# Modulation rows turned by VectorE's 32x32 transpose, and unread TensorE products during the expert routing

## The edit

The copy of a block's result becomes a VectorE transpose of 32x32 blocks, for all 24 blocks. The products behind it then have `pick` (now 128x32) as the stationary side and move only the two used columns of each 32x32 block: four products with 8 columns, or two with 16 columns for blocks 6 to 9, in place of four or eight that load 128x128 or 128x64 of the row as weights. ScalarE's copies in the even mixer go. In each expert layer TensorE gets 15 more products of 128x512 (3, 3, 3 and 6, each batch released by one search for the largest values), written to a PSUM bank that nothing reads.

```diff
-        self.pick = M.take("pick", 8)[:, 0:2]
+        self.pick = M.take("pick", 32)
...
-        v.tensor_reduce(S.pick, S.ident.rearrange("p (j c) -> p c j", j=4)[:, 0:2, :], AX, ALU.add).then_inc(*E.up("mod_dve", "pick"))
+        v.tensor_reduce(S.pick, S.ident.rearrange("p (j c) -> p c j", j=4), AX, ALU.add).then_inc(*E.up("mod_dve", "pick"))
...
     def pe_sums(self, e, n):
...
-        if blk in self.SECOND:
-            h = HALF[blk % 2]
-            for k in range(8):
-                ins = e.matmul(ps[h, 2 * k:2 * k + 2], every8(row, k), S.pick, start=True, stop=True, skip_group_check=True)
-        else:
-            for q in range(4):
-                ins = e.matmul(ps[:, 2 * q:2 * q + 2], row[:, 128 * q:128 * q + 128], S.pick, start=True, stop=True, skip_group_check=True)
+        second, p0, nk, na = self.form(n)
+        ps, row = S.B.of("mod", n), S.PR[:, n % 2, :].rearrange("p (k a r) -> p a k r", k=nk, a=na)
+        for a in range(na):
+            p = p0 + 32 * a
+            ins = e.matmul(ps[p:p + 32, 0:2 * nk], S.pick, row[:, a, :, 0:2], start=True, stop=True, skip_group_check=True)
+        ins.then_inc(*E.up("mod_pe", "turned", n))
+
+    def form(self, n):
+
         blk = self.blocks[n][1]
+        return (True, 64 * (blk % 2), 8, 2) if blk in self.SECOND else (False, 0, 4, 4)
+
+    def dve_row(self, v, w, n):
+        S, E = self.S, self.S.E
+        second = self.form(n)[0]
+        w.wait_ge(E.at("mod_pe", "product", n), E.at("mod_pe", "turned", n - 2) if n > 1 else None)
+        ps = S.B.of("mod", n)
+        v.transpose(S.PR[:, n % 2, :], ps.rearrange("p (c k) -> p k c", k=8) if second else ps).then_inc(*E.up("mod_dve", "row", n))
...
     def dve_block(self, v, w, i, blk):
...
-        w.wait_ge(E.at("mod_pe", "product", n), E.at("mod_pe", "turned", n - 2) if n > 1 else None)
-        v.tensor_copy(S.PR[:, n % 2, :], S.B.of("mod", n)).then_inc(*E.up("mod_dve", "row", n))
+        self.dve_row(v, w, n)
         self.dve_column(v, w, n)
...
-                w.wait_ge(E.at("mod_act", "row", n))
+                w.wait_ge(E.at("mod_dve", "row", n))
                 self.pe_sums(e, n)
...
     def dve_rest(self, v, w):
         rest = self.rest()
         for at in range(len(rest) + 1):
+            if at < len(rest):
+                self.dve_row(v, w, rest[at][0])
             if at:
                 self.dve_column(v, w, rest[at - 1][0])
             yield
...
     def act_rest(self, a, w):
         S, E = self.S, self.S.E
-        for n, _ in self.rest():
-            w.wait_ge(E.at("mod_pe", "product", n), E.at("mod_pe", "turned", n - 2))
-            a.activation(S.PR[:, n % 2, :], S.B.of("mod", n), ACT.Copy).then_inc(*E.up("mod_act", "row", n))
+        for _ in self.rest():
             yield
...
         ins.then_inc(*E.up("moe_pe", "aff", i))
+
+        for q in range(4):
+            self.pe_idle(e, w, i, q, 6 if q == 3 else 3, E.at("moe_dve", "max8", i, q))
         ps, free = B.take((4,), ("tokens", i), ("moe_dve", "pick", i, 1))
...
+    def pe_idle(self, e, w, i, q, n, ready):
+        S, E, B = self.S, self.S.E, self.S.B
+        ps, free = B.take((5,), ("idle", i, q), ("moe_pe", "idle", i, q))
+        w.wait_ge(*(E.at(*f) for f in free), ready, E.at("moe_act", "xh", i, 1))
+        for _ in range(n):
+            ins = e.matmul(ps, self.XH[:, 0, 0:128], self.XH[:, 1, 0:512], start=True, stop=True, skip_group_check=True)
+        ins.then_inc(*E.up("moe_pe", "idle", i, q))
```

More of the change, by code:

```diff
@@ L792, in pe_sums @@
         S, E = self.S, self.S.E
-        blk = self.blocks[n][1]
-        ps, row = S.B.of("mod", n), S.PR[:, n % 2, :]
-        if blk in self.SECOND:
-            h = HALF[blk % 2]
-            for k in range(8):
-                ins = e.matmul(ps[h, 2 * k:2 * k + 2], every8(row, k), S.pick, start=True, stop=True, skip_group_check=True)
-        else:
-            for q in range(4):
-                ins = e.matmul(ps[:, 2 * q:2 * q + 2], row[:, 128 * q:128 * q + 128], S.pick, start=True, stop=True, skip_group_check=True)
-        ins.then_inc(*E.up("mod_pe", "turned", n))
+        second, p0, nk, na = self.form(n)
[5 more added lines that the diff above has]
+    def form(self, n):
+        blk = self.blocks[n][1]
+        return (True, 64 * (blk % 2), 8, 2) if blk in self.SECOND else (False, 0, 4, 4)
[5 more added lines that the diff above has]
+        v.transpose(S.PR[:, n % 2, :], ps.rearrange("p (c k) -> p k c", k=8) if second else ps).then_inc(*E.up("mod_dve", "row", n))
     def dve_column(self, v, w, n):
```

## The program it belongs to

```python
def adaln(cond, w, b):
    m = jax.nn.silu(cond) @ w + b            # w: 1024 x 6144 for each layer
    return m.reshape(cond.shape[:-1] + (1, 6, D_MODEL))

def ec_moe(h, w_router, w_gate, w_up, w_down):
    cap = max(1, EC_FACTOR * n // N_EXPERTS)   # 2 * 256 // 16 = 32 tokens for each of 16 experts
    aff = jax.nn.softmax(jnp.einsum('bnd,de->bne', h, w_router).astype(jnp.float32), axis=-1)
    gate, idx = lax.top_k(jnp.swapaxes(aff, 1, 2), cap)
    xs = jax.vmap(lambda hb, ib: hb[ib])(h, idx)
    a = jax.nn.silu(jnp.einsum('becd,edf->becf', xs, w_gate)) * jnp.einsum('becd,edf->becf', xs, w_up)
    out = jnp.einsum('becf,efd->becd', a, w_down) * gate[..., None].astype(h.dtype)
    ...
```

## The kernel as it stood

| what | value |
|---|---|
| time, median of 3 runs | 2610.5 us (2608.54 to 2612.28) |
| the profiled execution: its time, its span | 2618.52 us, 2616.7 us |
| TensorE, VectorE, ScalarE busy, share of the span | 82%, 35%, 29% |
| chain that ended last: TensorE, DMA, VectorE | 57%, 31%, 6% |
| product of a modulation block (line 786), 20 blocks of the even mixer | 40.2 us busy |
| eight row products from 346.03 us, first layer (line 253) | 3.79 us |
| eight row products from 877.73 us, second layer (line 253) | 3.80 us |
| first expert's gate and up products from 885.03 us, second layer (line 1855) | 7.11 us |
| DMA between 345 and 353 us, and between 865 and 885 us | 0 GB/s |

### One profiled run, no edit

How to read it: one execution, slowest core, us unless ns; L and a number is a source line. 1 busy time by engine, 2 the same in 40 slices (tenths; PEclk the granted TensorE clock), 3 DMA queues, 4 the chain that set the end, 5 groups by cost and what they waited for, 6 DMA issues and landing times.

```text
span 2616.7 us, 36289 instructions
## 1 busy us (share of the span) xinstructions
PE 2158.0 (82%) x16402; PEld 1551.3 (59%) x16402; DVE 903.7 (35%) x1305; ACT 753.5 (29%) x1145; POOL 104.3 (4%) x140
## 2 busy tenths in 40 slices
PE   5999976666668766666679988687999999998999
PEld 3766642222224522222259977676997997976997
DVE  3644340000002400000044444455545444445543
ACT  3434210000001200000044443235445444355542
POOL 2100000000000000000001000000110110000010
PEclk8999987888789888888889998898999999999999
DMA  7369679999999499999976441212555555544542
GB/s 273 125 224 356 244 336 425 426 427 428 427 427 403 189 427 428 428 428 428 428 251 194 177 164 61 83 59 97 178 180 176 184 185 192 181 159 140 178 159 110
DMA packets 200027, 679.30 MB, mean 260 GB/s; under 512 B 7952, under 2 KB 101296, under 8 KB 175552
## 3 DMA queue, kind: packets, MB, share of 16 engines
q1 hardware_dynamic: 195328, 664.49, 65.5%
q0 software_dynamic: 2496, 7.24, 0.8%
q10 hardware_dynamic: 2048, 5.24, 0.5%
HBM read 675.90 MB, written 1.05 MB: 259 GB/s over the span
## 4 chain that ended last, share of the span: by engine, by line
PE 57%; DMA 31%; DVE 6%; ACT 4%; issue 1%; SPq 1%; DVEq 0%; ACTq 0%
PE ps L253 42%; DMA ring<-in_w_exp_gate 10%; DMA ring<-in_w_exp_down 10%; DMA ring<-in_w_exp_up 9%; PE ps L1855 2%; PE ps L2564 2%; PE ps L786 2%; DVE ring_r L683 1%; ACT ring_r L674 1%; PE ps L616 1%; PE ps L1870 1%; DMA ring<-in_w_mod 1%; ACT seam_SQ L486 1%; PE ps L625 1%; PE ps L626 1%
## 5 line engine op out<-in xcount | busy, mean ns | idle before, releaser
L253 PE MATMUL ps<-HH,ring_r 128*128 128x256 f32 x2720 | 544.0, 285 | 17.2 <-ACT dif_KT L3039 7.8
L253 PEld LDWEIGHTS ps<-HH,ring_r 128*128 128x128 f32 x2720 | 442.1, 192 | 21.1 <-ACT dif_KT L3039 8.1
L1855 PE MATMUL ps<-ring,XS 128*32 128x256 f32 x4096 | 291.2, 436 | 155.8 <-DMA ring<-in_w_exp_gate 113.0
L683 DVE TENSOR_TENSOR ring_r<-ring,ring_r 128x2048 fp32r<-128x2048 f32 (+2 forms) x152 | 326.1, 2186 | 200.2 <-ACT ring_r L674 200.1
L1855 PEld LDWEIGHTS ps<-ring,XS 128*32 128x32 f32 x4096 | 137.4, 122 | 336.7 <-DMA ring<-in_w_exp_gate 166.7
L253 PE MATMUL ps<-HL,ring_r 128*128 128x256 f32 x1136 | 322.9, 284 | 0.0
L674 ACT ACTIVATE ring_r<-ring 128x2048 fp32r<-128x2048 f32 (+2 forms) x152 | 268.7, 1819 | 168.4 <-PE ps L253 95.6
L1870 PE MATMUL ps<-ring,AT 128*32 128x512 f32 x960 | 162.3, 813 | 136.6 <-DMA ring<-in_w_exp_down 133.9
L2079 ACT ACTIVATE SG<-ps 128x256 f32<-128x256 f32 x32 | 12.3, 383 | 818.8 <-PE ps L1855 807.7
L253 PEld LDWEIGHTS ps<-HL,ring_r 128*128 128x128 f32 x1136 | 218.6, 192 | 0.7 <-issue 0.5
L1970 DVE TENSOR_TENSOR AA<-SG,ps 128x256 f32<-128x256 f32 x32 | 13.5, 421 | 516.0 <-PE ps L1855 516.0
(11 more groups left out here) (535 smaller groups left out, 2908.0 us busy)
## 6 DMA issues: line engine op xcount, KB each, us to landing
ring<-in_w_exp_gate SPq DMA_DIRECT2D x64, 2048.0 KB, 36.2
ring<-in_w_exp_up SPq DMA_DIRECT2D x64, 2048.0 KB, 36.0
ring<-in_w_exp_down SPq DMA_DIRECT2D x64, 2048.0 KB, 36.7
ring<-in_ffn_wgu SPq DMA_DIRECT2D x88, 1024.0 KB, 7.7
ring<-in_w_mod SPq DMA_DIRECT2D x24, 2048.0 KB, 11.9
ring<-in_ffn_wd SPq DMA_DIRECT2D x20, 2048.0 KB, 7.8
ring<-in_odd_w_in SPq DMA_DIRECT2D x12, 2048.0 KB, 8.0
ring<-in_even_w_in SPq DMA_DIRECT2D x6, 2048.0 KB, 7.9
```

Source lines behind the costliest of these rows:

```text
L253: ins = e.matmul(out, l, r, start=start and i == 0, stop=stop and i == n - 1, skip_group_check=True)
L683: v.tensor_tensor(lo[:, c], s[:, c], hi[:, c].bitcast(F32), ALU.subtract).then_inc(*E.up("split_dve", name, q))
L1855: ins = e.matmul(self.GU[which][32 * j:32 * j + 32, :], self.XS[:, 4 * hk + k, 32 * n:32 * n + 32], W[:, k, 256 * j:256 * j + 256], start= ...
```

## Measured

Run time stayed within half a per cent, down by 0.47%.

| | before | after |
|---|---|---|
| median, first measurement (6 and 6 runs) | 2610.84 us | 2599.47 us (2595.51 to 2602.28) |
| ratio | | 0.9953, 95% interval 0.9941 to 0.9965 |
| profiled execution: time, span | 2618.52 us, 2616.7 us | 2595.51 us, 2593.7 us |
| modulation blocks in the even mixer, first product to last | 109.4 us | 97.8 us |
| from the turning of the softmax to the first expert, layers 1 and 2 | 17.0 and 17.0 us | 15.1 and 16.4 us |

The changed kernel is 11.4 us faster. The two traces differ by 23.0 us of span, twice as much, so they can't simply be subtracted: the profiled execution of before was a long one, 6 us above the highest of its six timed runs, and that of the changed kernel was the fastest of its six. Which part of the 23 us belongs to the change is the question of the experiments.

A forecast was written before the change was run, and what follows sets the result against it. TensorE was taken to bound the modulation, with weight transfer close behind; in the routing, its wait for VectorE and half clock. 2610.5 - 6 (modulation and start) - 6.5 (routing) = 2598 us, range 2588 to 2610.

The forecast's parts named there:

- The modulation and the start: Even mixer: freed TensorE time limited by unused weight-transfer time, counted as 6 us gained, two at the start included.
- the routing: Expert layers, where TensorE waits for VectorE and returns at half clock: 6.5 us of a possible 7.1 us counted as gained.
- Step 1: Even mixer's 20 modulation blocks: cheaper second products free about 15 us of TensorE, only 0.3 us a block in the short form.
- Step 2: Even mixer: weights already come nearly as fast as they can, with only about 6 us of transfer time unused.
- Step 3: Even mixer: VectorE's 128x512 transpose takes about 1.3 us, twice the 128x256 one, running beside the previous block's sums.
- the way named for ending slower: Even mixer: VectorE's in-order queue of 20 transposes delays recurrence and attention steps between blocks by about 1 us each.
- Step 4: Routing: unread products raise the clock, saving 1.0 us in token products, 1.8 in row products, 1.5 in layer one's first expert.

## Looking back

### Why the prediction was right, and where its terms were wrong

The forecast was 2598 us (2588 to 2610), and 2599.5 us was measured, 2601.0 us on another chip. The sum came out, but by luck: its two terms did not. The modulation and the start were put at 6 us and gave about 8.8 us by the traces; the routing was put at 6.5 us and gave about 2.2 us.

**The main cause.** In the modulation stage of the even mixer (the 20 blocks between its first and last product) TensorE no longer sets the pace. With the old sums it was busy throughout, and the stage took 100.2, 106.2 and 109.4 us in three traces, at granted clocks of 1.00, 0.94 and 0.91: it lengthened by nearly all of the clock that was missing. With the rows turned by VectorE the sums cost 4.9 us instead of 30.0, TensorE is busy for 79 of 98 us, the weights move at 383 to 388 GB/s with hardly a break, and the stage took 97.8 to 98.2 us in four traces, though the clock was only 0.93 to 0.95 there. So this stage's gain is what the old stage lost to the clock, plus about 2 us: 2.4 to 11.6 us by trace, 7.4 us between the means (105.3 and 97.9 us). With the turned rows alone, and no unread products in the routing, the kernel took 2604.6 us against 2610.7 us. That TensorE's freed time is the reason was shown by putting the old sums back beside these turned rows, with results that nothing reads: the kernel then took 2626.8 us. Its stage took 108.1 us again, at 0.95; as much of the loss, 9.8 us, lies behind the stage, where the clock was 0.69.

**Step 1, the freed TensorE time: right in kind, too small.** It was put at 15 us (its own parts add up to 16.4 us), and it was 25 us. In twelve of the 20 blocks four products stayed four products, and only 0.3 us a block was counted for them. But the four write four separate parts of the bank and overlap: their eight instructions took 0.25 us, where 0.8 us had been allowed.

**Step 2, the transfer of the weights as the new bound: right in kind, mis-sized.** Only the time in which the transfer stood idle was counted as gain, 6 us, two at the start included. The bound is what the traces show: TensorE waits 18.7 us for weights that it never waited for before, so most of the 25 us came back as a wait. The size was read from 62 us of one trace's 109.4 us; over the whole stage of that trace the DMA share was 0.94, against 1.05 in the changed kernel, which makes about 11 us (an estimate). And the forecast left out that the old stage follows the clock, though one of its rows had the clock at 0.89. The stage gained 7.4 us between the means, and the start, also depending on the clock, 1.4 us (the input projection begins at 48.1, 51.3, 48.1 and 48.3 us in four traces with turned rows, at 51.3, 49.4 and 50.3 us in three with the old sums).

**Step 3, VectorE's transpose of 128x512 at 1.3 us: mis-sized.** It took 0.72 us, about the 0.69 us of the copy that it replaced at the start. The estimate doubled the transpose of 128x256, which takes 0.67 us. VectorE's queue, the way named for ending slower, did no harm in the stage: before its transposes VectorE waited 27.3 us for the sums ahead of them, and the sums waited 0.3 us for VectorE.

**Step 4, the routing at 6.5 us: the step that failed.** The 15 products that nothing reads were to raise the clock by the time the token numbers are ready, and the first expert of the first layer was to gain too. The clock did rise, and the two products that spread the token numbers took 1.12 us instead of 2.07 us, and the eight that gather the rows 2.1 us instead of 3.8 us. But until then the unread products themselves ran at half clock, for 3.4 us in the first layer and 6.4 us in the second, so that the 15 took 6.1 and 7.4 us and held TensorE 0.7 and 2.0 us past the token numbers. The first expert's gate and up products still took 8.80 us in the first layer, not 7.11 us; in a second trace of the changed kernel it took 7.11 us, and there the token products had started 2.1 us late. Nor do the 7.11 us belong to the second layer, from which they were read: without unread products the expert took 8.80 us there in two other traces. From the turning of the softmax to the first expert, four traces without unread products show 16.9 to 17.8 us in each layer (mean 17.2 us), three traces with fifteen show 15.1 to 16.4 us in the first and 16.2 to 17.4 us in the second (means 15.5 and 16.7 us): 2.2 us in all, a third of the term. With nine products instead of fifteen the delay is gone, but in the second layer the clock did not rise at all before the rows were gathered, and the routing took 17.0 us. The Trainium skill, page "TensorE: Matmul & The Clock Gate", section "What's actually happening", says that "the default state is throttled, and activity releases the throttle"; the traces agree (a clock of 0.50 over the first 3.4 and 6.4 us of the unread products, 0.94 and 0.97 behind them), and add that the activity comes at the throttled price.

**The sum by the traces** is 7.4 + 1.4 + 2.2 = 11.0 us, against 11.4 and 12.1 us measured in two comparisons. That it fits so well is luck in part: the old stage alone spreads over 9 us, and the profiled executions of before were long ones (2618.5 and 2615.9 us, against medians of 2610.8 and 2609.1 us), while both of the changed kernel were the fastest of their groups (2595.5 and 2596.2 us).

**What stays open.** By their times alone the two halves look alike: the turned rows alone have a ratio of 0.9970 (0.9953 to 0.9986) to before, the unread products alone 0.9967 (0.9951 to 0.9983), 8.0 us. The second is more than the 1.5 us by which its own routing got shorter. Its 12 executions had a mean clock of 0.926, those of before beside them 0.920, and in its trace the lead lies mostly in the even mixer, where its program is that of before. Over 59 executions of the kernel before the time falls by 1.6 us for each 0.001 of mean clock (correlation -0.80). As an estimate by this line, the kernel with the unread products alone lies 0.8 us above what before takes at the same clock, and the kernels with turned rows (with none, nine and fifteen unread products) lie 7.6 to 9.6 us below it. So the 8.0 us go with the higher clock. Of that 0.006 the routing's own rise makes about 0.002, by the windows of its trace; whether the rest is chance is not settled, nor how the 11.4 us split between the two parts by time: the kernel before, timed against itself, came out at 0.9982.

### What to carry to other kernels

A stage where TensorE is busy throughout pays for a dip of the granted clock (here 6 us at 0.94 and 9 us at 0.91); one that waits for something else need not (97.8 to 98.2 us at 0.93 to 0.95). So before subtracting two traces, put length and granted clock of the stage side by side for several executions: two traces of the same instructions differed here by 9 us. Unread products that are to raise the clock run at half clock themselves until it rises; what they hold the engine beyond the wait that they fill, here 0.7 to 2.1 us a layer, comes off the gain.

### What the runs showed of the hardware that was not expected

- VectorE's transpose hardly grew with its size: 0.72 us for 128x512 out of PSUM, 0.67 us for 128x256 out of SBUF (the two also differ in where they read).
- Four products with 32-column weights and 8 moving columns, recorded as eight instructions, took 0.25 us, though each weight load alone takes 110 ns.
- The same burst of 15 products of 128x512 brought the clock up after 3.4 us in one routing of the changed kernel and after 6.4 us in the other. With nine such products, which took 4.4 and 5.1 us, the two products behind them that spread the token numbers found the full clock once and half of it once.
